# Expert weights in 24 KB runs, one transfer per expert after the down products

## What was changed

The host puts the three matrices of an expert into one array, in the order in which a slot holds them, so that each partition's share of an expert is one run of 24 KB in memory. Before, that share was a run of 8 KB in each of `w_gate` and `w_up` and two runs of 4 KB in `w_down`. The first six experts are still loaded by parts, of 8 KB a partition each. Later ones are loaded by one transfer each, issued when the down products of the block in the slot are done; the gate and up products wait for the whole of it.

```diff
--- before.py
+++ after.py
@@ -53,7 +53,7 @@
 
 
 def encoder_layer(nc, A_x, A_cols, A_consts, A_rope, A_rows, A_win, A_wq, A_wkv, A_wrg, A_wig, A_wout,
-                  A_wrt, A_wgate, A_wup, A_wdown, y_prompt, y_sample):
+                  A_wrt, A_experts, y_prompt, y_sample):
     f32, f32r, i32 = mybir.dt.float32, mybir.dt.float32r, mybir.dt.int32
     ALU = mybir.AluOpType
     ACT = mybir.ActivationFunctionType
@@ -438,17 +438,10 @@
             load_res(0)
             load_res(1)
 
-            wg_v = A_wgate.rearrange("e (p c) n -> e p (c n)", c=DC)
-            wu_v = A_wup.rearrange("e (p c) n -> e p (c n)", c=DC)
-            wd_v = A_wdown.rearrange("e (k p) n -> e p k n", p=P)
-
             def load_part(s, e, part):
 
                 w = slot_at(s)[:, part * DC * F:(part + 1) * DC * F]
-                if part < 2:
-                    sp.dma_start(w, (wg_v, wu_v)[part][e]).then_inc(s_wg[s], 16)
-                else:
-                    sp.dma_start(w.rearrange("p (k n) -> p k n", k=FC), wd_v[e]).then_inc(s_wd[s], 16)
+                sp.dma_start(w, A_experts[e][:, part * DC * F:(part + 1) * DC * F]).then_inc((s_wg, s_wg, s_wd)[part][s], 16)
 
             def load_expert(s, e):
                 for part in range(3):
@@ -486,22 +479,11 @@
                 table = b if at is None else at + 2 * j
                 codes = [sp.value_load(ctl[0:1, bass.ds(table + q, 1)], min_val=0, max_val=2 * NE - 1) for q in range(2)]
                 for q, code in enumerate(codes):
-                    w = slot_at(2 * j + q)
-
-                    sp.wait_ge(g("gu"), b + q + 1)
-                    sp.sem_inc(g("load_go"), 1)
-                    for part, view in ((0, wg_v), (1, wu_v)):
-                        sp.dma_start(w[:, part * DC * F:(part + 1) * DC * F],
-                                     view[bass.ds(code & (NE - 1), 1)].rearrange("e p n -> (e p) n"),
-                                     bounds_check="skip_entire_dma", cond=(code < NE)).then_inc(s_wg[2 * j + q], 16)
-                for q, code in enumerate(codes):
-                    w = slot_at(2 * j + q)
 
                     sp.wait_ge(g("dn"), b + q + 1)
                     sp.sem_inc(g("load_go"), 1)
-                    sp.dma_start(w[:, 2 * DC * F:].rearrange("p (k n) -> p k n", k=FC),
-                                 wd_v[bass.ds(code & (NE - 1), 1)].rearrange("e p k n -> (e p) k n"),
-                                 bounds_check="skip_entire_dma", cond=(code < NE)).then_inc(s_wd[2 * j + q], 16)
+                    sp.dma_start(slot_at(2 * j + q), A_experts[bass.ds(code & (NE - 1), 1)].rearrange("e p n -> (e p) n"),
+                                 bounds_check="skip_entire_dma", cond=(code < NE)).then_inc(s_wg[2 * j + q], 16)
 
             for j in range(PAIRS):
                 load_pair(1, j, C_NEAR)
@@ -1083,7 +1065,7 @@
 
                 for q in range(2):
                     w = slot_at(2 * j + q)
-                    pe.wait_ge(s_wg[2 * j + q], i * 32 + 32)
+                    pe.wait_ge(s_wg[2 * j + q], i * 16 + 32)
                     if q == 0:
                         pe.wait_ge(g("xT"), b + 2)
 
@@ -1111,7 +1093,7 @@
                         pe.wait_ge(g(f"xg{(j + 1) % PAIRS}"), i * 16 + 16 * ((j + 1) // PAIRS + 1))
                     turn_half((j + 1) % PAIRS, q)
 
-                    pe.wait_ge(s_wd[2 * j + q], i * 16 + 16)
+                    pe.wait_ge(s_wd[2 * j + q], 16)
                     pe.wait_ge(g("hTe"), b + q + 1)
 
                     pe.wait_ge(g("ye"), b + q + 1)
@@ -2049,7 +2031,8 @@
         "w_kv": np.concatenate([wkv[..., :NOPE].reshape(KVL, -1), wkv[..., NOPE:].reshape(KVL, -1)], axis=1),
         "w_rg": a["w_rg"][0], "w_ig": a["w_ig"][0], "w_out": a["w_out"][0],
         "w_router": np.concatenate([a["w_group"][0], a["w_router"][0]], axis=1),
-        "w_gate": a["w_gate"][0], "w_up": a["w_up"][0], "w_down": a["w_down"][0],
+        "experts": np.concatenate([a["w_gate"][0].reshape(NE, P, -1), a["w_up"][0].reshape(NE, P, -1),
+                                   a["w_down"][0].reshape(NE, FC, P, D).transpose(0, 2, 1, 3).reshape(NE, P, -1)], axis=2),
     }
     nc = bacc.Bacc("TRN2", target_bir_lowering=False, num_devices=1, dynamic_dma_scratch_size=4096)
     arrays, args = {}, []
```

## What the kernel has to compute

```python
for e in range(N_EXPERTS):                       # 32
    h = jax.nn.silu(t @ w_gate[e]) * (t @ w_up[e])   # (1024 x 256) each
    out = out + gates[:, e:e + 1] * (h @ w_down[e])  # (256 x 1024)
```

## The kernel as it stood

| What | before |
|---|---|
| median of three runs | 702.2 us |
| the profiled execution, its own time | 706.81 us |
| its span | 705.0 us |
| TensorE matmul busy | 661.9 us, 94% |
| DMA share, 420 to 440 us | 0.86, 317 GB/s |
| DMA share, 440 to 460 us | 0.86, 324 GB/s |
| DMA share, 460 to 480 us | 0.90, 356 GB/s |
| DMA share, 480 to 500 us | 1.02, 417 GB/s |
| DMA share, 620 to 640 us | 1.02, 417 GB/s |
| granted TensorE clock, mean | 0.985 |

### Its profile

The page is one execution under the profiler, slowest core; times in us unless marked ns, Lnnn a source line. Parts: engine busy times, 40 slices in busy tenths (PEclk is TensorE's granted clock), DMA queues, the critical chain, the costliest instruction groups (busy, mean ns, idle before and its releaser), DMA issues.

```text
span 705.0 us, 12536 instructions
## 1 busy us (share of the span) xinstructions
PE 661.9 (94%) x4458; PEld 442.8 (63%) x4458; DVE 397.2 (56%) x912; ACT 261.0 (37%) x494; POOL 247.5 (35%) x305
## 2 busy tenths in 40 slices
PE   3999999899999999899999989999999999999984
PEld 3887886686546666587786655555555555555431
DVE  3672699634975667637888587743223232322317
ACT  5625788632666777612212111111111111111123
POOL 5257275101937569810000122344232313223110
PEclk9999999999999999999999699999999999999998
DMA  7812210030042000087545768889999999999767
GB/s 239 253 37 63 60 36 26 1 127 31 0 185 114 2 2 1 2 344 279 183 153 191 281 249 318 313 347 413 416 418 415 417 415 416 416 416 415 296 262 290
DMA packets 50914, 155.87 MB, mean 221 GB/s; under 512 B 9508, under 2 KB 22948, under 8 KB 42672
## 3 DMA queue, kind: packets, MB, share of 16 engines
q1 hardware_dynamic: 42704, 136.32, 50.8%
q0 software_dynamic: 6432, 12.60, 4.9%
q10 hardware_dynamic: 1728, 6.29, 2.3%
HBM read 169.86 MB, written 19.92 MB: 269 GB/s over the span
## 4 chain that ended last, share of the span: by engine, by line
PE 73%; DVE 11%; DMA 6%; SPq 4%; issue 3%; ACT 2%; POOL 0%; POOLq 0%; ACTq 0%; DVEq 0%
PE bank L1093 15%; PE bank L803 11%; PE bank L1000 9%; PE bank L1120 8%; PE bank L841 5%; PE bank L824 3%; DMA ring<-in_w_up 3%; PE bank L1066 3%; PE bank L872 2%; PE bank L850 2%; SPq L494 2%; PE bank L1013 2%; DVE tmp L1723 2%; PE bank L828 1%; PE bank L832 1%
## 5 line engine op out<-in xcount | busy, mean ns | idle before, releaser
L1093 PE MATMUL bank<-ring,tmp 128*64 128x256 f32 x896 | 99.3, 379 | 2.1 <-DMA ring<-in_w_up 1.3
L670 POOL DMA_INDIRECT expert_rows<-mix,row_now x40 | 41.1, 1027 | 159.5 <-ACT mix L1402 134.4
L1093 PEld LDWEIGHTS bank<-ring,tmp 128*64 128x64 f32 x896 | 65.6, 137 | 37.9 <-issue 9.2
L803 PE MATMUL bank<-u_high,w_high 128*128 128x256 f32 (+3 forms) x224 | 78.2, 349 | 3.4 <-DVE u_low L1660 3.0
L803 PE MATMUL bank<-u_high,w_low 128*128 128x256 f32 (+3 forms) x224 | 76.6, 342 | 0.0
L803 PE MATMUL bank<-u_low,w_high 128*128 128x256 f32 (+3 forms) x224 | 76.5, 341 | 0.0
L660 POOL DMA_INDIRECT tmp<-xn_rows,idx_now x22 | 23.1, 1050 | 113.8 <-DVE idx_now L1500 96.5
L1932 DVE SCALAR_TENSOR_TENSOR rope<-rope,bank 64x256 f32<-64x256 f32 x40 | 16.6, 415 | 82.1 <-ACT rope L1395 81.1
L1395 ACT ACTIVATE rope<-bank 64x256 f32<-64x256 f32 x40 | 15.1, 378 | 127.9 <-PE bank L1093 123.5
L1402 ACT ACTIVATE mix<-bank,gate_now 128x512 f32<-128x512 f32 x40 | 27.5, 687 | 90.1 <-PE bank L1120 90.1
L1000 PE MATMUL bank<-ring_parts,mix_parts 128*128 128x512 f32 x192 | 57.1, 394 | 0.0
(11 more groups left out here) (326 smaller groups left out, 1287.1 us busy)
## 6 DMA issues: line engine op xcount, KB each, us to landing
ring<-in_w_up SPq DMA_DIRECT2D x28, 1024.0 KB
ring<-in_w_down SPq DMA_DIRECT2D x28, 1024.0 KB
ring<-in_w_gate SPq DMA_DIRECT2D x28, 1024.0 KB
mix<-in_w_gate SPq DMA_DIRECT2D x12, 1024.0 KB, 11.8
mix<-in_w_up SPq DMA_DIRECT2D x12, 1024.0 KB, 14.8
mix<-in_w_down SPq DMA_DIRECT2D x12, 1024.0 KB, 16.6
ring<-in_w_in SPq DMA_DIRECT2D x13, 512.0 KB, 4.0
ring<-expert_rows SPq DMA_DIRECT2D x12, 512.0 KB, 9.2
```

The source lines that it names most:

```text
L670: po.indirect_dma_start(ys_d.rearrange("r (t n) -> (r t) n", t=2), bass.IndirectOffsetOnAxis(row_now[:, 2 * j + q:2 * j + q + 1], 0), ysb[ ...
L803: last = pe.matmul(psum[u % ZB][0:m, 0:tn], w[:, t % W_RING, k, 0:m], x[:, k, t0:t0 + tn], start=(k == 0 and p == 0), stop=(k == DC - 1 an ...
L1093: last = pe.matmul(psum[q][t * WB:(t + 1) * WB, 0:F], xT[:, j, c, q * WB:(q + 1) * WB], w[:, (t * DC + c) * F:(t * DC + c + 1) * F], start ...
```

## Timing with the edit

New time over old: 1.0395, so slower.

The changed kernel takes 730.67 us (median of four runs, 727.77 to 733.73), against 702.27 us (701.41 to 703.36) for the kernel before, timed beside it: 1.0395 times as long, 95% interval 1.0367 to 1.0424. The profiled execution took 727.77 us, the shortest of the four, with a span of 725.9 us, 20.9 us more than the span before. TensorE matmul is busy for 667.1 us, 92%; the mean granted clock is 0.975.

The account below looks back on a forecast made before the run. The prediction took TensorE, running without a gap in the expert stage, to set the time, with transfers nearly as tight; 5 + 2.5 - 6 = +1.5 us on the last landing, forecast 703.3 us, range 700.6 to 708.5.

Parts of the forecast that it names:

- the later release: Expert loads: release moves from gate and up to down products, about 6 us later; costs 2 to 6 us, say 5.
- the wait for the whole expert: Last expert: gate products also wait for its down weights, 1 MB more, costing 2.5 us at 415 GB/s.
- the expert stage had no gaps: Expert stage: TensorE's only wait for weights is 1.3 us, before the last pair; the most to remove, 0.19%.
- larger packets move more: Expert loads: 7.4 us an expert in 24 KB runs against 7.7; some 20 experts after 468 us win 6 us.
- its own price of a packet: DMA queues: estimate of 13 ns a packet and 26.9 GB/s an engine, from a line through both queues.
- the sum itself: Last weights' landing: 5 + 2.5 - 6 = +1.5 us, all of which TensorE would see.
- a way to more: DMA queues: gather and scatter packets queue behind 24 KB ones and every pair stalls; no size or own chance given.

## Afterwards

### Why the prediction was wrong

The main cause of the measured 28 us is the 24 KB packet. With everything of the change kept but runs of 8 KB in place of 24 KB, the kernel took 707.61 us instead of 730.67; that is 23 us. The 5 us then left come from the later release together with the wait for the whole expert: with gate and up in 16 KB runs, down in 8 KB runs and the release and waits of before, the kernel took 701.79 us, beside 702.68 for the kernel before. In the changed kernel itself these 5 us don't appear: it waits for no weights, and 26.8 us of its loss are waits for gathers and the lower clock behind them.

How the packet does it: gathers and scatters run in another queue on the same 16 DMA engines. With 8 KB runs the load queue took 89.0% of 16 engines in 100 us for 4,726 packets, 0.30 us each; with 12 KB 88.7% for 3,242, 0.44 us; with 24 KB 85.4% for 1,606, 0.85 us (some of its packets are of 4 bytes; a full one takes 0.31, 0.46 and 0.91 us, medians). The median scatter landed in 6.8, 7.5 and 10.8 us in that stretch. Each step of the landing is 5 to 7 times the step of the full packet (0.7 / 0.15 and 3.3 / 0.45). A scatter is 80 packets in the trace, 5 an engine, and a gather 144, 9 an engine (40 scatters and 22 gathers make the 6,368 packets of the queue): an estimate that lets one large packet go ahead of each small one. The traces bear that out: where both queues had work, 65 small packets went with 72 large ones in 2 us at 8 KB, and 48 with 50, all of 24 KB, in 3 us; and a scatter whose rows were almost all left out, but not its packets, still took 10.6 us to land. The Trainium skill ("DMA: Bandwidth & Descriptors", section "Queues, rings and completion order") says that a DMA engine goes round the queues that have work, and changes only at the end of a packet, typically of 9 to 17 descriptors. The traces agree on the going round; what they show as a turn is one run or row, not several.

Why that costs 23 us at 24 KB and nothing at 12 KB: a scatter has 10.8 us until its buffer is written again. At 7.5 us nobody waits. At a median of 10.8, ScalarE waits 50.2 us in all, the next scatter and the next gather are issued late, and a gather so delayed, itself up to 22 us long, reaches TensorE too late seven times, for 18.7 us. In three of these waits TensorE's granted clock falls from 1.00 to 0.50, from 2.4 to 1.2 GHz, and the same matmuls take 8.1 us more. The counts suggest why it is a step. The two scatters and the gather of a pair are 19 packets an engine, 304 in the 12.34 us from pair to pair, about 2,460 in 100 us (an estimate; 2,484 were counted at 8 and at 12 KB). At one for one they find enough turns beside 3,242 load packets, and not beside 1,606: at 24 KB small packets pile up until the load queue runs empty, as from 573.5 to 575.5 us, where 207 of them went and no full load packet. No run between 16 and 24 KB, and none with fewer small packets, tests that.

Point by point:

- That the expert stage had no gaps, and the change could win 1.3 us at most, was right: with the loads in larger runs and the old release the wait went, and the time did not change by more than the interval.
- That larger packets move more was right, though by less than foretold: 415 GB/s with 8 and 4 KB runs, 420 to 429 with 24 KB, 1 to 3%, where 4% (7.7 to 7.4 us an expert) was estimated. It was worth at most the 1.3 us above, because TensorE and not the transfers set the pace before.
- That the later release and the wait for the whole expert cost more than that was right too: with 8 KB runs the waits for weights are 5.4 us instead of 1.3, and the time is 4.9 us longer. The prediction's 5 us for the release and 2.5 us for the wait, less about 2 us that 8 KB in place of 4 KB runs win by its own price of a packet (an estimate), come near that.
- The step that failed is the sum itself, 5 us for the release plus 2.5 for the longer wait less 6 for larger packets. It treated the loads as the only traffic on the DMA engines, and so put what larger packets do to gathers and scatters at nothing. "Gather and scatter packets queue behind 24 KB ones, and every pair stalls" stood beside it as a way to more, without a price. What the runs show in its place is 23 us. The prediction's own price of a packet, an estimated 13 ns and 26.9 GB/s, makes 0.93 us of 24 KB (0.91 measured) against 0.32 of 8 KB. Five such turns make 3 us more on a scatter's landing of 6.6, nearly all of its 10.8 us of room, and nine make 5.5 us more on a gather's 8.4. That would not have given the 23 us, but it was reason for a range far beyond 708.5 us.
- A slip beside it: the sum of +1.5 us on 702.2 is 703.7 us, not the 703.3 named. Nothing hangs on it.

### What to carry to other kernels

A run length is a price on two sides: the transfer's own rate, which here rose by 1 to 3% from runs of 4 and 8 KB to 24 KB, and the turn that every small packet of another queue has to wait for, which trebled from 8 KB runs (0.31 to 0.91 us). Before lengthening the runs of a bulk load, take the small transfers that share the engines, multiply their packets per engine by the growth of the large packet, and compare with the time from their issue to the wait on them; and see whether there are still as many large packets as small ones in a round. And a release may be moved to a later point for free only while the loads have room; here TensorE already waited 1.3 us for the last of them.

### What the runs showed of the hardware that was not expected

- Rows that an indirect transfer skips still take their turns: a scatter with all rows but one left out landed in a median of 10.6 us, against 10.8 us with all of them.
- The loss is a step, not a slope: 12 KB runs stay within the noise of 8 KB ones of the same release (708.3 against 707.61 us), and 16 KB runs mixed with 8 KB ones, at the release of before, within that of the kernel before (701.79 against 702.68); 24 KB costs 23 us.
- The two queues took turns nearly packet by packet, small against large: in 3 us 48 packets of a scatter went with 50 load packets of 24 KB.
- Seven waits of TensorE, of 5.3 us at most, cost almost half as much again in clock: 18.7 us idle, 8.1 us slower matmuls, with the clock at 0.50 after three of them.
